# A hybrid decoder trunk on eight cores: matmul jobs, casts and one GpSimd split put at other steps of a hand-written order

## The chip, the cores and the metric

The kernel runs on all 8 cores of one Trainium2 chip. Each core computes one block of 128 rows of the output, from all rows before it, and the cores exchange nothing. The time of an execution is that of the slowest core, in device microseconds (us). Each core has TensorE (PE, matmuls), VectorE (DVE), ScalarE (ACT), GpSimd (POOL) and SyncE (SP, which only issues DMAs here). Each engine runs its own instruction stream in order, and semaphores are the only coupling between the streams.

## The reference

One layer: a normalised input is projected, three groups of heads work on parts of the projection, and their gated results are projected back; a gated embedding is added last.

```python
u = rmsnorm(h, norm_g)
z = u @ w_in                                   # 1024 x 1024 by 1024 x 5648
y_rg  = rglru(rg_x, ...) * silu(rg_gate)       # conv of 4 taps, two gates, a linear scan over time
y_fox = forgetting_attention(fq, fk, fv, ff) * silu(f_gate)   # 8 heads of 64, causal, with decay
y_ml  = mlstm(mq, mk, mv, mi, mf, mo) * silu(m_gate)          # 4 heads of 128, matrix memory by chunks of 128
h = h + concat(y_rg, y_fox, y_ml) @ w_out
gate = sigmoid(rmsnorm(h, ple_norm_g) @ w_ple_gate)
h = h + gate * (p @ w_ple)
```

## The kernel before

Every product is float32 in quality: an operand is split into a high part (ACT, or POOL for the core's own weights, rounds it) and a low part (DVE, or POOL, subtracts), and a "step" of TensorE (`step`, L470 to L472) is three matmuls of 128x128 by 128x512: high by high, low by high, high by low.

The order of each engine is written out by hand. TensorE goes through phases of 64 steps (`phase`): first the values of the attention, then phase 1 (input of the recurrence, `rg_step`), phases 2 and 3 (keys and values of the two pairs of mLSTM heads, 8 units of 8 steps, one unit per block of rows), phase 4 (keys of the attention), then a loop of 40 steps "beside" the attention heads (`beside`; 4 of the core's own weights, then 36 "tail" chunks) and a last part (transposes of h, ple, gate). Between the steps stand jobs, at places that dictionaries give (`extra`):

- Phase 1: `gate_sums` (L628 to L631), `gate_maxima`, `gate_spread` (L644 to L646), and `rg_gates(c, h)` (L604), which wait for DVE's chains `gates_logs`, `gates_weights` (from L1409), `gates_maxima`, `gates_exponents` (from L1433) and the conv taps (L1336).
- Phase 2: `four_transposes` (L660) of `tok`, which ACT writes (L1035) after its part of the recurrence; `own_k_transposes`, `own_scores`, `own_part`; `state(q, b)` (L757, L760), which adds block b to the matrix memory and needs `kw` of unit b + 1 (DVE, L1523).
- In phases 2 to 4 step k of a phase's first unit also waits for the low part of its weight chunk (`main_lo`, L1268). A unit's first step waits until the bank it writes has been read (`s_zx`, `s_mk`).
- Beside the heads: `scores(h)` (L688 to L690), the transposes of the probabilities (`probs_transposes`, L703), `fox_pair` (L720), `rg_gate_transposes` (step 13, L781), `fox_gate_transposes` (L790; its second call at step 28 waits for the fifth count of `s_fo`, DVE's `fox_gate(1)`, L1642 and L1644).

ACT and DVE have loops over the same step numbers: `HIGH_AT` and `LOW_AT` say at which place they round and subtract which tail chunk; other work (`gate_parts`, `maxima`, `probs_out`, `fox_gate`) stands at places given by `if i == ...`. At place i = 25 DVE runs `probs_out(5)`, `maxima(7)` and `y_low(2)` (L1552), then tail chunk 24; then 25, `probs_out(6)`, 26, 27, and at place 28 `fox_gate(1)`.

POOL splits the core's own weights in order: a CAST (L456) and a subtraction (L458) for each chunk. Its last four chunks (ple) wait first for a count of `s_sc`, the scores that are done. SP's ten late loads (`late`) wait for the same semaphore's count 8, except the first two.

Of the kernel before, what the change touches and what calls it, by code (L numbers as in the profile page):

```python
# [15 lines left out]
KD = D // P  # L16
HALF = 512
NB = S // P
OWN = NB - 1
# [9 lines left out]
FOX_H, FOX_D = 8, 64  # L29
# [16 lines left out]
N_TAIL = len(TAIL)  # L46
# [11 lines left out]

TAIL_LAST = {3: 1, KD + 3: 2}

HIGH_AT = {0: (2,), 1: (3,), 3: (4,), 4: (5,), 5: (6,), 6: (7,), 8: (8, 9), 10: (10,), 11: (11, 12), **{n - 1: (n,) for n in range(13, N_TAIL)}}
LOW_AT = {0: (2,), 1: (3,), 3: (4,), 4: (5,), 7: (6,), 8: (7,), 9: (8,), 10: (9,), 12: (10, 11), **{n + 1: (n,) for n in range(12, 26)},
          27: (26, 27), 28: (28,), 29: (29, 30), 30: (31,), **{n - 1: (n,) for n in range(32, N_TAIL)}}
OWN_STEPS = [("in", g, k) for g in range(4) for k in range(KD)] + [("in", 4, k) for k in range(4)]
# [95 lines left out]
def hybrid(nc, io):  # L160
    ctx = ExitStack()
    with ctx:
# [60 lines left out]
        tok = at("tok", [P, HALF], F32, RB + 4224 + 2 * KB)  # L223
# [117 lines left out]
        s_tr = sem("own_T_saved")  # L341
# [98 lines left out]
        @block.gpsimd  # L440
        def _(g):

            g.memset(wg[:, :, 2 * NG:].bitcast(F32), 0.0).then_inc(s_wg, 1)
            g.wait_ge(s_wg, 1)
            g.wait_ge(l_wg, 16)
            g.tensor_copy(wg[:, :, 0:NG], wg_raw[:, :, :]).then_inc(s_wg, 1)
            g.wait_ge(s_wg, 2)
            g.tensor_tensor(wg[:, :, NG:2 * NG], wg_raw[:, :, :], wg[:, :, 0:NG], ALU.subtract).then_inc(s_wg, 1)

            for j in range(len(OWN_STEPS)):  # L450
                i = j % OWN_RING
                g.wait_ge(l_own[i], 16 * (j // OWN_RING + 1))
                if j == O_PLE:

                    g.wait_ge(s_sc, 2)
                g.tensor_copy(own_h[i][:, :], own_raw[i][:, :]).then_inc(s_oh, 1)  # L456
                g.wait_ge(s_oh, j + 1)
                g.tensor_tensor(own_l[i][:, :], own_raw[i][:, :], own_h[i][:, :], ALU.subtract).then_inc(s_osp, 1)  # L458
            for n in LOW_POOL:
                g.wait_ge(s_lh, n + 1)  # L460
                g.tensor_tensor(late_l[n][:, :], late_raw[n][:, :], late_h[n][:, :], ALU.subtract).then_inc(s_lsp, 1)  # L461

        @block.tensor
        def _(pe):
# [168 lines left out]
            def gate_maxima():  # L633

                pe.wait_ge(s_gd, GD_WEIGHTS)
                tp(pV[0:96, 128:256], mxw[:, 0:96], ident)
                tp(pV[0:96, 256:384], mxw[:, ML_H:96 + ML_H], ident)
                tp(pV[0:96, 384:512], col_c[:, :], ident).then_inc(s_gs, 1)
# [154 lines left out]
            def phase(g, blocks, extra):  # L793
# [15 lines left out]
                18: [lambda: rg_gates(0, 0)],  # L809
                20: [lambda: rg_gates(0, 1)],  # L810
                22: [lambda: gate_columns()],
                35: [lambda: gate_sums()],
                43: [lambda: gate_maxima()],
                50: [lambda: rg_gates(1, 0)],
                54: [lambda: rg_gates(1, 1)],
                58: [lambda: gate_spread()],
            })

            before = [OWN] + list(range(OWN))
            extra = {  # L820
                7: [lambda: four_transposes(tok, [(s_ot, 1), (s_eb, 1)], s_mqt)],
                16: [lambda: rg_gates(2, 0)],
                20: [lambda: rg_gates(2, 1)],
                14: [lambda: own_k_transposes(0, (s_tr, 1))],
                18: [lambda: own_scores(0, (s_tr, 1))],
                23: [lambda: own_part(0, (s_oe, 1))],
                42: [lambda: rg_gates(3, 0)],
                48: [lambda: rg_gates(3, 1)],
                46: [lambda: q_transposes()],
            }  # L830
            for b in range(OWN - 1):
                extra.setdefault(KD * (b + 2) + 6, []).append(lambda b=b: state(0, b))
            phase(2, before, extra)

            extra = {
                3: [lambda: state(0, OWN - 1)],
                7: [lambda: inter(0, (s_qs, 2))],
                15: [lambda: own_k_transposes(1, (s_md, 2))],
                18: [lambda: own_scores(1, (s_tr, 1))],
                23: [lambda: own_part(1, (s_oe, 2))],  # L840
            }
            for b in range(OWN - 1):
# [37 lines left out]
            for m, (k, h) in enumerate(GATE):  # L880
                n = H_ORDER.index(k)
# [12 lines left out]
        def _(act):  # L894
# [294 lines left out]
            for i in range(N_BESIDE):  # L1189
                if i in (24, 31):  # L1190
                    r = i // 31
                    y_out((s_fo, 3 * r + 3), yh[1][:, 2 * r:2 * r + 2, :], fox_g[:, 2 * P * r:2 * P * (r + 1)])
                main_hi(*(N_MAIN + n for n in HIGH_AT.get(i, ())))
                if i in EARLY_AT:
                    late_hi(EARLY_AT[i])
                if i == 1:
                    keys_out(NB - 1)
                if i == 2:
                    nc.scalar.preload_act_table_set("exp_and_others")
                if i == 7:  # L1200
                    y_out((s_yt, 1), yh[2][:, :, :], pT[:, :])
                    probabilities(0)
                for h in range(FOX_H):
                    if i == PT1_AT[h] and h < FOX_H - 1:
                        probabilities(h + 1)
                    if i == PT0_AT[h]:
                        probs_out(h)
                if i in (PT1_AT[3], PT1_AT[6] + 1):
                    fox_gate_out(i // (PT1_AT[3] + 1))
                if i == 9:  # L1210
                    act.wait_ge(s_og, 2)
                    gate_parts((s_tu, 1), pA0, mg_t, fox_o)
                if i == 16:
                    act.wait_ge(s_og, 3)
                    gate_parts((s_tu, 2), pA1, fox_g, fox_o)
                if i == 15:
                    y_out((s_yr, 1), yh[0][:, :, :], y_rg[:, :, :].rearrange("p e t -> p (e t)"))
                if i == 21:
                    for h in range(2):
                        act.dma_start(x_own[h][:, :], io["x"][OWN, :, half(h)]).then_inc(l_xo, 16)  # L1220
                late_hi(*LATE_AT.get(i, ()))
# [27 lines left out]
        def _(dve):  # L1249
# [368 lines left out]
            for b in range(NB):  # L1618
                if b == 6:
                    dve.wait_ge(s_ot, 3)  # L1620
                    stt(mg_t[:, :], mg_t[:, :], 1.0, pO[:, :], ALU.add, ALU.mult).then_inc(s_og, 1)
                    dve.wait_ge(s_og, 1)
                    stt(ml_og[:, :], ml_og[:, :], 1.0, mg_t[:, :], ALU.add, ALU.mult).then_inc(s_og, 1)
                normalise(b + 1, FOX_K_BANK[b], eps_r[:, b:b + 1])
                if b:
                    keys_out(b - 1)
                if b == 2:
                    ml_sum(1)
                if b == 6:
                    ml_out(0)  # L1630
                if b == NB - 1:
                    ml_out(1)
                if b == 6:
                    dve.wait_ge(s_pTh, 1)
                    v.tensor_tensor(pT_l[:, :, :], pT_raw[:, :, :], pT_h[:, :, :], ALU.subtract).then_inc(s_pTl, 1)
                    main_lo(N_MAIN, N_MAIN + 1)
# [24 lines left out]
            for i in range(N_BESIDE):  # L1661
                if i == 1:
                    keys_out(NB - 1)
                for h in range(FOX_H):
                    if i == PT1_AT[h]:
                        probs_out(h)
                    if i == SCORES_AT[h]:
                        maxima(h)
                if i == 8:
                    y_low(0, yl[2][:, :, :], pT[:, :], yh[2][:, :, :])  # L1670
                if i == 10:
                    dve.wait_ge(s_ot, 5)
                    stt(mg_t[:, :], fox_o[:, :], 1.0, mg_t[:, :], ALU.add, ALU.mult).then_inc(s_og, 1)
                if i == 13:
                    y_flat = y_rg[:, :, :].rearrange("p c t -> p (c t)")
                    dve.wait_ge(s_rgt, 1)
                    stt(y_flat, y_flat, 0.5, pA0[:, :], ALU.mult, ALU.mult).then_inc(s_yr, 1)
                if i == 18:
                    dve.wait_ge(s_ot, 7)
                    stt(fox_g[:, :], fox_o[:, :], 1.0, fox_g[:, :], ALU.add, ALU.mult).then_inc(s_og, 1)  # L1680
                if i == 16:
                    y_low(1, yl[0][:, :, :], y_rg[:, :, :].rearrange("p e t -> p (e t)"), yh[0][:, :, :])
                if i in (19, 28):
                    dve.wait_ge(s_og, 4)
                    fox_gate(i // 28)
                if i in (23, 31):
                    fox_out(i // 31)
                if i in (25, 31):
                    r = i // 31
                    y_low(2 + r, yl[1][:, 2 * r:2 * r + 2, :], fox_g[:, 2 * P * r:2 * P * (r + 1)], yh[1][:, 2 * r:2 * r + 2, :])  # L1690
                main_lo(*(N_MAIN + n for n in LOW_AT.get(i, ())))
                if i in EARLY_AT:
                    late_lo(EARLY_AT[i])
# [99 lines left out]
```

## Time and profile before

| | |
|---|---|
| median of 3 runs | 391.56 us (389.82 to 392.28) |
| profiled execution | 389.27 us, span of its slowest core 387.4 us |
| spans of cores 0 to 7 | 387.4, 384.1, 384.3, 386.1, 386.9, 382.9, 382.8, 386.4 us |
| busy, slowest core | PE 94%, DVE 56%, ACT 50%, POOL 23% |

The rows below are from the profiled execution, core 0 unless another is named. Times are us from the span's start. A row of the timeline gives its start, the busy time, engine, line, operation, written tile and read tiles, shapes and a count where like instructions are merged, and in brackets the engine's idle time before it and what ended that. The ends of matmuls are modelled: consecutive ones overlap in the rows.

### The profile page before, as it was taken

To read this page: it belongs to the slowest core of one execution; us is meant where nothing else is said; L and a number is where in the kernel's file an instruction comes from. 1 tells how busy PE (TensorE), PEld (TensorE's weight loads), DVE (VectorE), ACT (ScalarE), POOL (GpSimd) and SP (SyncE) were. 2 spreads that over 40 slices of the span, in tenths; PEclk is the share of its full clock that TensorE was granted. 3 is DMA by queue.
4 is the path that set the end of the run, shared out by engine and by line. 5 is a ranking of instruction groups with operands and counts; after the bars stand their busy time and mean duration, and the time that the engine had idled before them with its cause. 6 is when DMAs were issued, how large, how long until landed. Compare 5 with 4: busy or idle time off the path is not lost.

```text
span 387.4 us, 4747 instructions; the slowest of 8 cores (382.8 to 387.4 us)
## 1 busy us (share of the span) xinstructions
PE 365.5 (94%) x1725; PEld 284.8 (74%) x1725; DVE 217.4 (56%) x387; ACT 194.5 (50%) x343; POOL 90.6 (23%) x91
## 2 busy tenths in 40 slices
PE   1999999999999999999899999999999889999895
PEld 0788887768767777876687888888888556767683
DVE  2753662625797923983751013433326899767675
ACT  3666662443928735647801003314226786665575
POOL 0000456711000064700000000365680063000220
PEclk9999999999999999999999999999999999999999
DMA  6999953301010122200500004521344974353951
GB/s 186 311 319 276 298 184 104 108 29 54 27 56 27 49 68 70 61 3 0 203 16 0 0 2 129 171 84 54 110 122 101 272 227 118 100 171 111 239 188 54
DMA packets 24135, 45.51 MB, mean 117 GB/s; under 512 B 2800, under 2 KB 3376, under 8 KB 24112
## 3 DMA queue, kind: packets, MB, share of 16 engines
q1 hardware_dynamic: 23408, 44.53, 38.4%
q10 hardware_dynamic: 704, 0.69, 0.7%
q8 instruction: 14, 0.23, 0.2%
q14 instruction: 9, 0.07, 0.1%
HBM read 44.64 MB, written 0.52 MB: 117 GB/s over the span
## 4 chain that ended last, share of the span: by engine, by line
PE 69%; DVE 14%; ACT 10%; DMA 3%; issue 2%; SPq 0%; ACTq 0%; DVEq 0%
PE pA L470 10%; PE pA L472 10%; PE pA L471 10%; PE pS L604 3%; DVE xc L1336 2%; DVE main_l L1268 2%; PE pO L470 2%; PE pO L472 2%; PE pO L471 2%; PE pT L703 2%; ACT main_h L907 2%; DMA late_raw<-in_w_gate 2%; DMA prm<-in_prm 2%; PE pCV L760 2%; PE pO L720 1%
## 5 line engine op out<-in xcount | busy, mean ns | idle before, releaser
L456 POOL CAST own_h<-own_raw 128x512 fp32r<-128x512 f32 x40 | 28.5, 712 | 218.0 <-DMA own_raw<-in_w_own 195.9
L470 PE MATMUL pA<-main_h,xh 128*128 128x512 f32 x188 | 78.4, 417 | 0.0
L472 PE MATMUL pA<-main_h,xl 128*128 128x512 f32 x188 | 73.6, 392 | 0.0
L471 PE MATMUL pA<-main_l,xh 128*128 128x512 f32 x188 | 73.3, 390 | 0.0
L1268 DVE TENSOR_TENSOR main_l<-main_raw,main_h 128x512 fp32r<-128x512 f32 x82 | 59.6, 762 | 7.9 <-ACT main_h L907 7.5
L458 POOL TENSOR_TENSOR own_l<-own_raw,own_h 128x512 fp32r<-128x512 f32 x40 | 56.0, 1400 | 3.2
L907 ACT ACTIVATE main_h<-main_raw 128x512 fp32r<-128x512 f32 x82 | 48.3, 624 | 9.9 <-DMA main_raw<-in_w_all 9.2
L472 PEld LDWEIGHTS pA<-main_h,xl 128*128 128x128 f32 x188 | 35.3, 188 | 7.8
L470 PEld LDWEIGHTS pA<-main_h,xh 128*128 128x128 f32 x188 | 35.3, 188 | 7.2 <-issue 1.0
L471 PEld LDWEIGHTS pA<-main_l,xh 128*128 128x128 f32 x188 | 35.4, 188 | 7.0 <-issue 1.0
L470 PE MATMUL pA<-xh,main_h 128*128 128x512 f32 x64 | 27.4, 428 | 0.0
L1523 DVE TENSOR_SCALAR kw<-pA,col_kw 128x128 f32<-128x128 f32 x28 | 8.5, 345 | 31.8 <-ACT vt L1080 31.7
L472 PE MATMUL pA<-xh,main_l 128*128 128x512 f32 x64 | 25.0, 391 | 0.0
L471 PE MATMUL pA<-xl,main_h 128*128 128x512 f32 x64 | 24.9, 390 | 0.0
L1336 DVE SCALAR_TENSOR_TENSOR xc<-zx,prm,xc 128x512 f32<-128x512 f32 (+3 forms) x24 | 23.3, 975 | 2.5 <-ACT xc L957 1.8
L1285 DVE SCALAR_TENSOR_TENSOR xl<-xraw,prm,xh 128x512 fp32r<-128x512 f32 x16 | 11.9, 751 | 21.8 <-ACT xh L915 21.4
L1080 ACT ACTIVATE vt<-pA,stat 128x256 f32<-128x256 f32 x16 | 7.5, 471 | 29.1 <-PE pA L472 29.0
L1488 DVE TENSOR_REDUCE hs<-sq 128x8 f32<-128x512 f32 x9 | 6.2, 684 | 27.6 <-ACT sq L1041 27.6
L915 ACT ACTIVATE xh<-xraw,prm 128x512 fp32r<-128x512 f32 x16 | 11.5, 722 | 15.8 <-DMA xraw<-in_xT 10.9
L461 POOL TENSOR_TENSOR late_l<-late_raw,late_h 128x512 fp32r<-128x512 f32 x4 | 5.3, 1318 | 46.0 <-ACT late_h L1187 46.0
L604 PE MATMUL pS<-xc,wad 128*128 128x512 f32 x32 | 15.1, 595 | 0.3 <-DVE xc L1336 0.3
L471 PEld LDWEIGHTS pA<-xl,main_h 128*128 128x128 f32 x64 | 12.0, 188 | 3.4 <-issue 1.2
(346 smaller groups left out, 703.8 us busy)
## 6 DMA issues: line engine op xcount, KB each, us to landing
main_raw<-in_w_all SPq DMA_DIRECT2D x40, 256.0 KB, 4.1
own_raw<-in_w_own SPq DMA_DIRECT2D x36, 256.0 KB, 2.6
main_raw<-in_w_out SPq DMA_DIRECT2D x24, 256.0 KB, 3.4
xraw<-in_xT SPq DMA_DIRECT2D x16, 256.0 KB, 8.0
xn<-in_x SPq DMA_DIRECT2D x8, 512.0 KB, 8.2
main_raw<-in_w_own SPq DMA_DIRECT2D x12, 256.0 KB, 5.4
late_raw<-in_w_gate SPq DMA_DIRECT2D x10, 256.0 KB, 7.3
main_raw<-in_w_gate SPq DMA_DIRECT2D x6, 256.0 KB, 9.4
```

Of the source, the lines that this page charges most:

```text
L456: g.tensor_copy(own_h[i][:, :], own_raw[i][:, :]).then_inc(s_oh, 1)
L458: g.tensor_tensor(own_l[i][:, :], own_raw[i][:, :], own_h[i][:, :], ALU.subtract).then_inc(s_osp, 1)
L470: mm(bank, st_h, mv_h, start=first, stop=False)
L471: mm(bank, st_h, mv_l, start=False, stop=False)
L472: return mm(bank, st_l, mv_h, start=False, stop=last)
L604: mm(pS[:, half(gate)], wad[:, gate, c, :], xc[c % 2][:, half(h)], start=True, stop=True).then_inc(s_rgp, 1)
L907: af(main_h[i][:, :], main_raw[i][:, :], ACT.Copy).then_inc(s_mh, 1)
L915: af(xh[:, k, half(h)], xraw[n][:, :], ACT.Identity, scale=prm[:, C_NG + k:C_NG + k + 1])\
L1268: v.tensor_tensor(main_l[i][:, :], main_raw[i][:, :], main_h[i][:, :], ALU.subtract).then_inc(s_msp, 1)
L1285: stt(xl[:, k, half(h)], xraw[n][:, :], prm[:, C_NG + k:C_NG + k + 1], xh[:, k, half(h)], ALU.mult, ALU.subtract).then_inc(s_xl, 1)
L1336: stt(xc[c % 2][:, lo:hi], zx[c % 3][:, lo - j:hi - j], prm[:, tap:tap + 1], xc[c % 2][:, lo:hi], ALU.mult, ALU.add).then_inc(s_cv, 1)
L1523: last = v.tensor_scalar(to[:, i, :], bank[:, i * CH:(i + 1) * CH], w, None, ALU.mult)
```

## The change

Places alone are changed; no operation is added or taken out.

- Phase 1: `gate_sums` from step 35 to 38, `gate_maxima` 43 to 46, `rg_gates(1, 1)` 54 to 57, `gate_spread` 58 to 60.
- Phase 2: `four_transposes` 7 to 10, `own_k_transposes` 14 to 15, `own_scores` 18 to 19, each `state(0, b)` four steps later (the last two now in phase 3, at steps 2 and 7). Phase 3: `inter(0)` 7 to 11, `own_k_transposes` 15 to 16, `own_scores` 18 to 19.
- The low parts of p (`pT_l`) and of the first two tail chunks: DVE does them after block 5 of phase 4 instead of after block 6.
- Beside the heads: ACT's first `gate_parts` from place 9 to 11 (behind `probs_out(0)`), DVE's product for it from 10 to 12 (behind `maxima(2)`); tail chunks 10 and 11 are rounded one place earlier, 12 one later, and the last one (35) one place earlier, ahead of the third late load's rounding.
- POOL's split of ple waits for the scores of all 8 heads, not of 2.

```diff
-HIGH_AT = {0: (2,), 1: (3,), 3: (4,), 4: (5,), 5: (6,), 6: (7,), 8: (8, 9), 10: (10,), 11: (11, 12), **{n - 1: (n,) for n in range(13, N_TAIL)}}
+HIGH_AT = {0: (2,), 1: (3,), 3: (4,), 4: (5,), 5: (6,), 6: (7,), 8: (8, 9), 9: (10,), 10: (11,), 12: (12, 13), **{n - 1: (n,) for n in range(14, N_TAIL - 1)}}
+HIGH_AT[N_TAIL - 3] += (N_TAIL - 1,)
...
                 if j == O_PLE:
 
-                    g.wait_ge(s_sc, 2)
+                    g.wait_ge(s_sc, FOX_H)
...
-                35: [lambda: gate_sums()],
-                43: [lambda: gate_maxima()],
+                38: [lambda: gate_sums()],
+                46: [lambda: gate_maxima()],
                 50: [lambda: rg_gates(1, 0)],
-                54: [lambda: rg_gates(1, 1)],
-                58: [lambda: gate_spread()],
+                57: [lambda: rg_gates(1, 1)],
+                60: [lambda: gate_spread()],
...
-                7: [lambda: four_transposes(tok, [(s_ot, 1), (s_eb, 1)], s_mqt)],
+                10: [lambda: four_transposes(tok, [(s_ot, 1), (s_eb, 1)], s_mqt)],
...
-                14: [lambda: own_k_transposes(0, (s_tr, 1))],
-                18: [lambda: own_scores(0, (s_tr, 1))],
+                15: [lambda: own_k_transposes(0, (s_tr, 1))],
+                19: [lambda: own_scores(0, (s_tr, 1))],
...
-            for b in range(OWN - 1):
-                extra.setdefault(KD * (b + 2) + 6, []).append(lambda b=b: state(0, b))
+            for b in range(OWN - 2):
+                extra.setdefault(KD * (b + 3) + 2, []).append(lambda b=b: state(0, b))
             phase(2, before, extra)
 
             extra = {
-                3: [lambda: state(0, OWN - 1)],
-                7: [lambda: inter(0, (s_qs, 2))],
-                15: [lambda: own_k_transposes(1, (s_md, 2))],
-                18: [lambda: own_scores(1, (s_tr, 1))],
+                2: [lambda: state(0, OWN - 2)],
+                7: [lambda: state(0, OWN - 1)],
+                11: [lambda: inter(0, (s_qs, 2))],
+                16: [lambda: own_k_transposes(1, (s_md, 2))],
+                19: [lambda: own_scores(1, (s_tr, 1))],
...
-                if i == 9:
+                if i == 11:
                     act.wait_ge(s_og, 2)
                     gate_parts((s_tu, 1), pA0, mg_t, fox_o)
...
-                if b == 6:
+                if b == 5:
                     dve.wait_ge(s_pTh, 1)
                     v.tensor_tensor(pT_l[:, :, :], pT_raw[:, :, :], pT_h[:, :, :], ALU.subtract).then_inc(s_pTl, 1)
                     main_lo(N_MAIN, N_MAIN + 1)
...
-                if i == 10:
+                if i == 12:
                     dve.wait_ge(s_ot, 5)
                     stt(mg_t[:, :], fox_o[:, :], 1.0, mg_t[:, :], ALU.add, ALU.mult).then_inc(s_og, 1)
```

## Rows read from the trace of the kernel before

**Rows 1.** Waits of PE: line, released by; us in total, times, longest

```profile
PE pCV L760 <- DVE kw L1523: 2.0, 3, 1.2
PE pA L470 <- DVE main_l L1268: 1.5, 1, 1.5
PE pT L703 <- ACT probsT L1093: 1.1, 1, 1.1
PE pS L674 <- DVE kn L1495: 0.8, 1, 0.8
PE pT L775 <- DVE ml_n L1580: 0.8, 1, 0.8
PE pT L660 <- ACT tok L1035: 0.7, 1, 0.7
...
PE pT L703 <- DVE probsT L1542: 0.7, 1, 0.7
```

**Rows 2.** Timeline of PE around `gate_sums` in phase 1

```profile
98.03 0.39 PE L471 MATMUL pA<-xl,main_h 128*128 128x512 f32 x1
98.25 0.39 PE L472 MATMUL pA<-xh,main_l 128*128 128x512 f32 x1
99.30 0.43 PE L628 MATMUL pCV<-gf,cst 128*128 128x64 f32 x2 [0.66 <-DVE gi L1403]
```

**Rows 3.** Timeline of DVE from `gate_sums` into phase 2

```profile
100.42 0.22 DVE L1409 SCALAR_TENSOR_TENSOR col_c<-pCV,gc 128x64 f32<-128x64 f32 x1 [0.37 <-PE pCV L631]
...
114.29 1.54 DVE L1336 SCALAR_TENSOR_TENSOR xc<-zx,prm,xc 128x512 f32<-128x512 f32 x2
...
124.44 0.68 DVE L1327 TENSOR_TENSOR zx<-pA,rstd_row 128x512 f32<-128x512 f32 x1
...
130.15 0.69 DVE L1268 TENSOR_TENSOR main_l<-main_raw,main_h 128x512 fp32r<-128x512 f32 x1 [0.39 <-ACT main_h L907]
```

**Rows 4.** Timeline of ACT, first and last of 20 rows, 0.4 us idle between them

```profile
117.05 0.69 ACT L968 ACTIVATE ra<-pS,prm 128x512 f32<-128x512 f32 x1 [3.18 <-PE pS L604]
...
131.05 0.67 ACT L1035 ACTIVATE tok<-pO,stat 128x512 f32<-128x512 f32 x1
```

**Rows 5.** Timeline of PE at the last state of phase 2

```profile
189.81 0.71 PE L760 MATMUL pCV<-vt,kw 128*128 128x130 f32 x4 [1.20 <-DVE kw L1523]
```

**Rows 6.** Timeline of DVE at the end of phase 4

```profile
294.33 0.69 DVE L1621 SCALAR_TENSOR_TENSOR mg_t<-mg_t,pO 128x512 f32<-128x512 f32 x1 [2.35 <-ACT mg_t L1164]
...
300.82 1.28 DVE L1268 TENSOR_TENSOR main_l<-main_raw,main_h 128x512 fp32r<-128x512 f32 x2
```

**Rows 7.** Timeline of ACT ahead of the first probabilities' copy

```profile
314.68 1.67 ACT L907 ACTIVATE main_h<-main_raw 128x512 fp32r<-128x512 f32 x3
```

**Rows 8.** Timelines of POOL and DVE during the split of ple

```profile
313.36 0.61 POOL L456 CAST own_h<-own_raw 128x512 fp32r<-128x512 f32 x1 [22.04 <-PE pCV L690]
...
316.44 1.60 POOL L458 TENSOR_TENSOR own_l<-own_raw,own_h 128x512 fp32r<-128x512 f32 x1
...
316.82 1.76 DVE L1268 TENSOR_TENSOR main_l<-main_raw,main_h 128x512 fp32r<-128x512 f32 x1
```

**Rows 9.** Timeline of DVE after the scores of the last head

```profile
349.45 1.23 DVE L1534 TENSOR_REDUCE fox_max<-pCV 128x1 f32<-128x1024 f32 x1 [1.25 <-PE pCV L690]
...
354.32 0.43 DVE L1644 SCALAR_TENSOR_TENSOR fox_o<-fox_g,fox_den 128x256 f32<-128x256 f32 x1
```

**Rows 10.** Timeline of PE at the second `fox_gate_transposes`

```profile
354.96 0.38 PE L790 MATMUL pS<-cst,fox_o 128*128 128x128 f32 x2
```

**Rows 11.** Windows, core 6, after its last matmul: us, busy times, PEclk, DMA share, GB/s

```profile
378.00:379.00 1.00, 0.14 (x1) 0.00 (x0) 0.89 (x3) 0.69 (x1) 0.00 (x0) 1.00 0.00 0
...
380.00:381.00 1.00, 0.00 (x0) 0.00 (x0) 0.32 (x1) 0.00 (x0) 0.00 (x0) 0.55 0.41 152
```

**Rows 12.** Timeline of PE at its start, first and last of twelve matmuls

```profile
8.64 1.19 PE L485 MATMUL pA<-main_h,xh 128*128 128x512 f32 x2 [8.64 <-ACT main_h L907]
...
13.46 0.59 PE L490 MATMUL pT<-main_l,xh 128*128 128x512 f32 x1
```

## The prediction

> **What bounds the kernel now.** TensorE is the busiest engine by far (table above), so I read first what it waits for. The list of its waits has one long one at the start, which the change does not touch, and eleven short ones, each at a place that the change moves or beside one: nine in [rows 1], one of 0.66 at `gate_sums` [rows 2] and a smaller one at `rg_gates(1, 1)`. Then I read the timeline of TensorE at each of them. Two matmuls of 512 columns start 0.23 us apart and show 0.39 of busy time [rows 2], so a step is 0.68, a matmul is due 0.23 after the start of the one before it, and a wait costs its idle time plus 0.16. All together they cost about 10 us; that is the most that the change can give. Last I read, in the timelines of DVE, ACT and POOL, what was late at each wait, and what stands behind it. "+0.8" below is a loss, "-0.8" a gain.
>
> **Gates of phase 1.** `gate_sums` was due at 98.25 + 0.23 = 98.48 and began at 99.30 [rows 2]: 0.82 lost. Three steps later it is due at 100.52 and waits for nothing: -0.8. But its result then comes 1.22 later on the clock, and DVE stood idle at L1409 for exactly that result [rows 3]. From there DVE has no idle time until the last conv tap, which ends at 115.83 [rows 3], so the taps end at 117.05. `rg_gates(1, 1)` moves by the same three steps, with the same work between: its wait stays as it was. ACT starts from that job and has 0.4 us idle until `tok` [rows 4], so `tok` comes at 131.72 + 1.22 = 132.95, and the rounding of weight chunk 23, just ahead of it, moves as much.
>
> TensorE now comes to this late work earlier. Old step 7 of phase 2 (ahead of it `four_transposes`, waiting 0.72 + 0.16 = 0.9 for `tok` [rows 1]) was due at 130.9, so step 0 at 130.9 - 7 x 0.68 = 126.1. New step 0 is due at 125.3 and must wait until DVE has read its bank, the row at 124.44, which ended at 125.12 [rows 3]. DVE reaches it about 0.9 later (1.22 less the 0.3 that it idled for `gate_spread`): 126.0, a new wait of +0.7. Step 7 is then due at 130.8, but the low part of chunk 23, begun at 130.15 as soon as ACT let it [rows 3], now ends at 132.06: +1.3. The core's own step behind it needs `tok` at 132.95, 0.2 after it is due: +0.2. `four_transposes` at step 10 finds `tok` ready: -0.9. Sum: -0.8 + 0.7 + 1.3 + 0.2 - 0.9 = **+0.5**. The waits are not removed; the chain through DVE and ACT starts 1.2 later and TensorE meets it at chunk 23. `own_k_transposes` and `own_scores` move one step with it and waited for nothing.
>
> **States.** Three states waited for `kw`: 2.0 + 3 x 0.16 = 2.5 [rows 1]; the last began at 189.81 after 1.2 + 0.16 [rows 5]. Four steps (2.7) later each finds it ready: -2.5. `kw` and its buffers come free for unit u + 2 in time, since unit u + 2 ends six steps behind the new place. But phase 3's first step waits for the same `kw` of unit 6, at 189.81. Without the waits it is due at 189.81 - 1.36 (this wait) - 0.76 (the middle one) + 2 x 0.68 + 0.46 (one more state now stands behind the last `rg_gates`) = 189.5: +0.3 to +0.4 stays. Sum **-2.1**. `inter(0)` four steps later delays DVE's `ml_sum(0)`, and with it the keys of the next pair, by 1.2; their first reader is five steps (3.4) behind, so nothing.
>
> **Low parts in an idle stretch.** DVE's two subtractions (1.28 [rows 6]) and `pT_l` (0.4) go into the 2.35 us that DVE idles ahead of L1621 [rows 6], after ACT has rounded; nothing else waits there. What stood behind them, the last block's norm, starts 1.3 earlier: the last transposes of keys wait no more (-0.8 - 0.16), and the product that `ml_y_transposes` needs is 1.3 earlier too, of which TensorE's own advance takes 1.0: -0.3. Sum **-1.3**.
>
> **First heads.** The copy of the first probabilities stood on ACT behind three roundings (1.67 [rows 7]) and two gate activations like `tok`'s (0.57 each start to start). One rounding and both activations go behind it, 1.7 in all, more than the 1.1 + 0.16 that TensorE waited [rows 1]; 0.15 is left: -1.1. The chunks that are now rounded earlier must have landed; if not, up to this 1.1 comes back. But `rg_gate_transposes` stays at step 13, and its input is now made on DVE behind `maxima(2)`: 0.3 from the last score to DVE, 1.23 for the maximum (as the last head's, below), 0.15, 0.69 for the product: 2.4 after `scores(2)`, when TensorE has one step (0.77) to do: +1.6. The wait for DVE's copy at step 16 (0.7 + 0.16 [rows 1]) goes, as DVE is free of the ple split: -0.8. Sum **-0.3**.
>
> **The ple split.** POOL's eight instructions ran from 313.36 [rows 8], when two heads' scores were there. A subtraction of POOL took 1.60 from 316.44, and DVE's subtraction that began inside it at 316.82 took 1.76 where it takes 0.64 alone [rows 6, 8]: it ended 0.54 after POOL's. Both its inputs are in SBUF; copies and maxima out of PSUM kept their time. The new place is behind the eighth head's scores, about 349.5 on the old clock. There DVE runs `maxima(7)` from 349.45, then `y_low`, two low parts, a copy, two low parts and `fox_gate(1)`, which ended at 354.75 [rows 9]; `fox_gate_transposes` began at 354.96 [rows 10]: 0.2 of slack. Six of these have both inputs in SBUF and now alternate with POOL's instructions. By the pattern of [rows 8] each ends 0.55 behind the POOL instruction that it meets: `y_low` +0.6, the two low parts behind a CAST and a subtraction +0.4 and +1.1, one of the next two +1.1, the product behind a CAST +0.3. With what follows, `fox_gate(1)` ends about 3.45 later, and TensorE waits **+3.25** at step 28. Bounds: 0, if DVE meets POOL in none of them; 4.5, if POOL takes the lead once more.
>
> The Trainium skill (SBUF — State Buffer, "Who interferes with whom") says that the two hold a shared port pair in turn, each for a whole instruction, and the other is blocked. By that, a low part would end its whole 0.64 behind POOL's, not 0.55, and the term would be 3.25 + 5 x 0.09 = 3.7; no row here shows the lock itself.
>
> **Tail.** The last chunk's low part was late by 1.5 + 0.16 [rows 1], because ACT waited for a late load ahead of rounding it. It is now rounded ahead of that wait. Late loads and their roundings still gate what follows, so I count -0.7 of 1.7, on this core; the core at 386.9 us has less of it.
>
> **Sum, core 0:** 0.5 - 2.1 - 1.3 - 0.3 + 3.25 - 0.7 = -0.65, so 386.7; a core at 386.9 without the tail's gain comes to about 387.0, and the slowest is what counts: -0.4 on a span of 387.4, or 388.9 for the profiled execution's 389.27. The median of the runs, 391.56, is 2.3 above that execution; the same -0.4 there gives **391.2**.
>
> **Rivals.** (a) *The split is hidden at its new place.* For it: POOL needs no result soon, and DVE idles 1.25 ahead of `maxima(7)`. Against: [rows 8] and a slack of only 0.2. It takes 3.25 off: 391.2 - 3.3 = 387.9. (b) *Slower: TensorE's clock falls in the wait at step 28.* After its last matmul, at about 378.1, core 6 shows the granted clock at 1.00 of 2.4 GHz, two microseconds later at 0.55 in a mean, so at 0.5 (1.2 GHz) for most of that window [rows 11]. An idle 3.25 can do the same. At the start the twelve matmuls from 8.64 to 13.46 are 0.43 apart, not 0.23 [rows 12]: 4.8 where 11 x 0.23 = 2.5 would do, so +2.3, 393.5. It decides from an idle time of about 2 us on; with 4.5 idle it would be 394.7. The Trainium skill (TensorE: Matmul & The Clock Gate, Part 1) has such a rule, that an idle array falls to the half clock; the end of core 6 agrees. (c) *States stay bound:* the `kw` chain is as late as before wherever it is read, and 1.2 of the 2.1 is lost at phase 3's first step: 392.4.
>
> **How the numbers follow.** Forecast 0.50, with its own range 389.9 to 392.6 (the lead of POOL, the tail on other cores, the roundings' loads); (a) 0.19; (b) 0.21; (c) 0.10. The range of 387.5 to 394.2 leaves out about 0.1 on each side: below it (a) with the tail's whole 1.7, above it (b) with the long wait. A measurement here tells about 1% (3.9 us) from no change. Faster than 387.6 needs (a) and more of the gates' or tail's terms: 0.13. Slower than 395.5 needs (b) with the long wait and a further loss: 0.06. Within 1%: 0.81.
>
> **What would show it.** Right: no wait at L628, but new ones at the first step of phase 2 and at chunk 23; none of L760's in phase 2; a wait of 1.6 at L781; POOL's split at about 349, DVE's low parts there at 1.2 to 1.8, and a wait of 3 or more at L790. Wrong: L790 without a wait (a), a granted clock of 0.5 behind it (b), or a wait at phase 3's first step of over 1 us (c). The forecast falls altogether if chunk 23's low part is in time, for then DVE and ACT were not bound by `gate_sums`.

## The result, and the profile after

The changed kernel is slower: a median of 395.75 us (395.58 to 398.33) against 390.69 us (389.56 to 392.28) for the kernel before in the same session, a ratio of 1.0148 [1.011, 1.0185]. The forecast was 391.2 us, about as before, with a range up to 394.2: the time lies above it. Medians here and below are of all executions of a kernel, in some kernels one or two in a slower state among them; every ratio leaves those out. The profiled execution took 395.58 us, with a span of 393.8 us on core 0 (the others 388.8 to 393.4); the execution of before, whose slowest core was core 0 too, had 387.4. The two differ by 6.4 us on that core, and that is what has to be found.

First the waits of TensorE but the one at the start, core 0 of the changed kernel (line and what released it; us in total, times, longest). Lines have moved by one or two against the kernel before: L471 to L473 are the three matmuls of a step, L605 is `rg_gates`, L761 the state, L782 and L791 the transposes of the gates of the first and of the last heads.

```profile
PE pA L471 <- DVE zx L1329: 3.5, 2, 3.2
PE pS L791 <- DVE fox_o L1646: 2.3, 1, 2.3
PE pCV L761 <- DVE kw L1525: 1.6, 1, 1.6
PE pA L782 <- DVE mg_t L1675: 1.4, 1, 1.4
PE pA L471 <- DVE main_l L1270: 0.8, 1, 0.8
PE pT L704 <- DVE probsT L1544: 0.6, 1, 0.6
PE pT L776 <- DVE ml_n L1582: 0.5, 1, 0.5
PE pA L471 <- DVE kw L1525: 0.3, 1, 0.3
```

Against [rows 1] the short waits are gone: no `gate_sums`, no `tok`, none of the states of phase 2, no `kn`, no ACT copy, no `main_l` of 1.5. Two of over 2 us have come. The one of 2.3 is, with the 0.6 at L704, the forecast one. The one of 3.2, for `zx`, is at a place that the forecast never looked at. This is TensorE there (start, busy time, line, tiles, shape, count, and in brackets the idle time before it):

```profile
115.94 0.39 PE L473 MATMUL pA<-xh,main_l 128*128 128x512 f32 x1
119.54 0.50 PE L471 MATMUL pA<-xh,main_h 128*128 128x512 f32 x1 [3.21 <-DVE zx L1329]
...
120.56 3.35 PE L605 MATMUL pS<-xc,wad 128*128 128x512 f32 x4
123.18 0.96 PE L471 MATMUL pA<-xh,main_h 128*128 128x512 f32 x1
```

119.54 is step 56 of phase 1, the first step of unit 7: it overwrites a bank and so waits until DVE has made `zx` out of it, `rg_input(5)`. DVE in the same stretch of the changed kernel:

```profile
101.67 0.22 DVE L1411 SCALAR_TENSOR_TENSOR col_c<-pCV,gc 128x64 f32<-128x64 f32 x1 [1.61 <-PE pCV L632]
...
114.75 2.33 DVE L1338 SCALAR_TENSOR_TENSOR xc<-zx,prm,xc 128x512 f32<-128x512 f32 x3
117.00 1.89 DVE L1270 TENSOR_TENSOR main_l<-main_raw,main_h 128x512 fp32r<-128x512 f32 x3
118.80 0.68 DVE L1329 TENSOR_TENSOR zx<-pA,rstd_row 128x512 f32<-128x512 f32 x1
```

As forecast, DVE idles 1.61 where it idled 0.37, starts 1.25 later than in [rows 3], and does not pause again. But the first step that waits for this late chain is not in phase 2: it is step 56, whose `zx` stands on DVE behind the conv taps and three low parts. In the kernel before the same places look like this (TensorE, then DVE):

```profile
115.88 1.98 PE L604 MATMUL pS<-xc,wad 128*128 128x512 f32 x4 [0.32 <-DVE xc L1336]
117.30 0.79 PE L470 MATMUL pA<-xh,main_h 128*128 128x512 f32 x1
...
119.08 0.39 PE L470 MATMUL pA<-xh,main_h 128*128 128x512 f32 x1
```

```profile
117.55 0.68 DVE L1327 TENSOR_TENSOR zx<-pA,rstd_row 128x512 f32<-128x512 f32 x1
```

`rg_gates(1, 1)` stood two steps ahead of step 56 and took 1.42, after a wait of 0.32 + 0.16. Step 56 began at 119.08, 0.85 after `zx` was ready (118.23). The change takes from the work ahead of step 56 the wait at `gate_sums` (0.82), that wait (0.48) and `rg_gates(1, 1)` itself (1.42, now behind it): 2.72. And `zx` is 1.25 later. 0.85 - 2.72 - 1.25 = -3.1, near the 3.21 of the trace.

Behind it, and behind the wait at step 28, TensorE's granted clock (the figure behind the busy times of the five engines; then DMA share and GB/s) falls to the lower of its two levels, 1.2 of 2.4 GHz: 0.51 in the mean of the first window below, 0.61 in the second, which holds some of the higher level too. Windows of the changed kernel, core 0:

```profile
120.00:123.40 3.40, 3.40 (x8) 1.70 (x6) 0.60 (x2) 0.69 (x1) 0.00 (x0) 0.51 0.00 0
...
361.50:365.80 4.30, 4.30 (x15) 3.20 (x15) 3.92 (x5) 1.42 (x3) 1.03 (x1) 0.61 0.08 10
```

In the first, the four matmuls of `rg_gates(1, 1)` take 2.62 from the first's start to the step behind them (120.56 to 123.18), where they took 1.42. The fall behind step 56 was seen on all 8 cores, the one behind step 28 on cores 0, 2, 4, 5 and 6. On core 1, whose wait at step 28 was the same 2.3 and ended at 358.12, it did not come:

```profile
358.18:362.48 4.30, 4.30 (x41) 3.58 (x43) 4.04 (x5) 1.42 (x3) 1.03 (x1) 1.00 0.39 116
```

That gives its price: from the second `fox_gate_transposes` to the first transposes of h core 1 takes 11.05 us, cores 0 and 4 12.63 and 12.61. So one fall costs 1.6 there.

Core 0's 6.4 us by stages, from the starts of the same matmuls in both traces:

| stage of core 0 | before | after | difference |
|---|---|---|---|
| start to `gate_columns` | 87.83 | 87.97 | +0.1 |
| to the last step of phase 1 | 37.63 | 41.49 | +3.9 |
| to the first step of phase 2 | 0.68 | 1.18 | +0.5 |
| to the first step of phase 3 | 65.62 | 63.60 | -2.0 |
| to its step 16 | 12.07 | 12.54 | +0.5 |
| to the first step of phase 4 | 37.36 | 37.46 | +0.1 |
| to its step 48 | 46.86 | 48.68 | +1.8 |
| to `ml_y_transposes` | 18.35 | 17.07 | -1.3 |
| to the fifth group of the probabilities' transposes | 19.99 | 19.68 | -0.3 |
| to the second `fox_gate_transposes` | 28.57 | 31.77 | +3.2 |
| to the first transposes of h | 12.80 | 12.63 | -0.2 |
| to the end | 19.63 | 19.72 | +0.1 |

The +1.8 in phase 4 is the wait of 1.55 for `kw` in the list above. It is 0 to 0.6 on the other cores of this kernel, and in the kernel before it also differs from core to core (0.66 on core 1, none on core 0). Behind it is a late load: DVE makes this `kw` behind six low parts, and ACT's rounding for one of them waited for its weights. ACT and DVE, core 0 of the changed kernel:

```profile
246.75 0.63 ACT L909 ACTIVATE main_h<-main_raw 128x512 fp32r<-128x512 f32 x1 [2.01 <-DMA main_raw<-in_w_all]
247.41 0.69 DVE L1270 TENSOR_TENSOR main_l<-main_raw,main_h 128x512 fp32r<-128x512 f32 x1 [1.95 <-ACT main_h L909]
```

So these 1.8 belong to this core in this execution; whether the change has a part in when that load lands was not tried.

### The profile page after: what moved, and what is told of

It reads as the page before. It is cut to its first block and busy times, and to the rows that moved or that the text cites. A ratio compares the mean times of both kernels' runs of the same rounds, so it can differ in the third digit from the quotient of the medians.

```text
span 393.8 us, 4747 instructions; the slowest of 8 cores (388.8 to 393.8 us)
## 1 busy us (share of the span) xinstructions
PE 369.4 (94%) x1725; PEld 286.7 (73%) x1725; DVE 216.2 (55%) x387; ACT 194.0 (49%) x343; POOL 92.2 (23%) x91
## 5 line engine op out<-in xcount | busy, mean ns | idle before, releaser
L457 POOL CAST own_h<-own_raw 128x512 fp32r<-128x512 f32 x40 | 29.5, 738 | 255.9 <-DMA own_raw<-in_w_own 198.9
L471 PE MATMUL pA<-main_h,xh 128*128 128x512 f32 x188 | 78.3, 416 | 1.5 <-DVE main_l L1270 0.8
L473 PE MATMUL pA<-main_h,xl 128*128 128x512 f32 x188 | 73.7, 392 | 0.0
L471 PEld LDWEIGHTS pA<-main_h,xh 128*128 128x128 f32 x188 | 35.3, 188 | 9.4 <-DVE main_l L1270 2.9
L473 PEld LDWEIGHTS pA<-main_h,xl 128*128 128x128 f32 x188 | 35.3, 188 | 7.8
L471 PE MATMUL pA<-xh,main_h 128*128 128x512 f32 x64 | 27.7, 433 | 3.2 <-DVE zx L1329 3.2
L473 PE MATMUL pA<-xh,main_l 128*128 128x512 f32 x64 | 25.3, 395 | 0.0
L471 PEld LDWEIGHTS pA<-xh,main_h 128*128 128x128 f32 x64 | 12.2, 190 | 7.6 <-DVE zx L1329 3.6
L605 PE MATMUL pS<-xc,wad 128*128 128x512 f32 x32 | 16.5, 642 | 0.0
```

The source lines that it names most:

```text
L471: mm(bank, st_h, mv_h, start=first, stop=False)
L473: return mm(bank, st_l, mv_h, start=False, stop=last)
L605: mm(pS[:, half(gate)], wad[:, gate, c, :], xc[c % 2][:, half(h)], start=True, stop=True).then_inc(s_rgp, 1)
```

## The experiments

**Each of the two suspects taken back.** Three kernels: the four jobs of phase 1 back at their old steps; the split of ple back behind two heads' scores; both. All else stays as changed.

```diff
-                38: [lambda: gate_sums()],
-                46: [lambda: gate_maxima()],
+                35: [lambda: gate_sums()],
+                43: [lambda: gate_maxima()],
...
-                57: [lambda: rg_gates(1, 1)],
-                60: [lambda: gate_spread()],
+                54: [lambda: rg_gates(1, 1)],
+                58: [lambda: gate_spread()],
```

> The changed kernel with the four gate jobs of phase 1 back at steps 35, 43, 54 and 58; all else as changed. Theory A (the loss sits in two places: a new wait of 3.2 us at step 56 of phase 1, for a bank that DVE reads late, with the half clock behind it, and the ple split's 3.2 us with a half clock behind that): the first goes, 0.8 at gate_sums and 0.5 at rg_gates(1, 1) come back, some 4.4 us less than the changed kernel, 391 us. Rival B (DVE and ACT are simply 1.2 us late from gate_sums on, so 1.2 is all that undoing it gives): 394.5 us. Rival C (the ple split is the whole loss): 395.7 us, as changed.

Measured 390.03 us, ratio to the kernel before 0.9999 [0.9973, 1.0026]. The waits for `zx` and for chunk 23 are gone, and `gate_columns` to phase 1's last step is back at 37.5 to 37.7 on every core. The wait at step 28 stays 2.30, and now the clock falls behind it on all 8 cores. Windows of this kernel, core 1:

```profile
352.20:355.40 3.20, 3.20 (x11) 2.16 (x9) 3.13 (x5) 0.94 (x2) 0.14 (x1) 0.56 0.29 89
```

```diff
-                    g.wait_ge(s_sc, FOX_H)
+                    g.wait_ge(s_sc, 2)
```

> The changed kernel with POOL's split of ple waiting for 2 heads' scores again; all else as changed. Theory A: the waits of 0.6 and 2.3 us at steps 28 go, with the half clock behind them where a core has it (1.6 us), and up to 1 us comes back beside the first heads: 392 us. Rival B: no matter, 395.7 us. Rival C: the whole loss goes, 390.7 us or less.

Measured 390.67 us, 1.0002 [0.9965, 1.0039]. The wait of 3.2 for `zx` stays, with the half clock behind it on 7 of 8 cores; step 28 does not wait, and 28.57 is back for the stretch ahead of it. Core 5, the one without the fall, takes 39.87 from `gate_columns` to phase 1's last step, five others 41.2 to 41.5: this fall costs 1.3 to 1.7. Cores 2 and 7, with a longer low stretch, take 42.6 to 42.8.

> Both undone: the four gate jobs at their old steps and the ple split behind 2 heads' scores; states, transposes, low parts and the heads' places as changed. Theory A: the two losses add, so both gains do: 387 us, 3.5 below the kernel before. Rival D (the two waits share one cause, the half clock, so that the second undo gives little): 390 us.

Measured 386.05 us, 0.9885 [0.9821, 0.995]: without the two, the rest of the change is a gain of about 4.5 us. All its waits of TensorE (core 0) but the one at the start:

```profile
PE pA L782 <- DVE mg_t L1675: 1.5, 1, 1.5
PE pCV L629 <- DVE gi L1405: 0.6, 1, 0.6
PE pT L776 <- DVE ml_n L1582: 0.5, 1, 0.5
PE pS L605 <- DVE xc L1338: 0.4, 1, 0.4
PE pA L471 <- DVE kw L1525: 0.3, 1, 0.3
```

So the two moves cost 4.0 and 4.6 us by the medians (390.03 and 390.67 less 386.05), and both together 9.7 (395.75, of the session before, less 386.05): each is a cause of its own.

**The missed reader, alone.** The changed kernel with one call on DVE put elsewhere: `rg_input(5)` ahead of `gates_maxima` instead of behind the taps and the low parts.

```diff
+            rg_input(5)
             gates_maxima()
             rg_conv(1, 1)
             main_lo(*range(KD + 10, KD + 13))
-            rg_input(5)
```

> The changed kernel, gate jobs at their new steps, but DVE reads the bank of unit 5 (rg_input(5)) right behind its first scan, ahead of gates_maxima and the conv taps, not behind them. Theory A: no wait at step 56 and no half clock there; the taps come 0.7 later, so rg_gates(1, 1) at step 57 waits about 1.1 and the next phase's first step and chunk 23 some 0.5 more each than forecast: 392 us. Rival B (it is the lateness of the chain, not the place of this one read): no gain, 395.7 us.

Measured 391.0 us, 1.003 [1.0003, 1.0058]. Step 56 no longer waits, and the clock stays up there. DVE and TensorE, core 0:

```profile
109.00 0.68 DVE L1329 TENSOR_TENSOR zx<-pA,rstd_row 128x512 f32<-128x512 f32 x1
```

```profile
114.07 1.98 PE L605 MATMUL pS<-xc,wad 128*128 128x512 f32 x4 [0.73 <-DVE xc L1338]
```

The rest of the chain is then near what the forecast had: waits of 0.7 at `rg_gates(1, 1)` and of 0.3 and 0.8 at phase 2's first step and at chunk 23. From `gate_columns` to phase 2's first step the core takes 38.5, before 38.3. The wait at step 28, and the fall behind it on five cores, are as in the changed kernel. One call is worth 4.8 us of the changed kernel by the medians of two sessions (395.75 to 391.0), 4.6 by the two ratios; this shows that the wait for `rg_input(5)`, with its clock, is the cause in phase 1, and not the three steps of `gate_sums` as such.

**The gates alone, in the kernel before.** Only the four jobs' steps are changed.

> The kernel before with nothing but the four gate jobs of phase 1 at their new steps (38, 46, 57, 60). Theory A: the wait of 3.2 us at step 56 with the half clock, 0.5 at the next phase's first step, and four_transposes, still at step 7, waits 1 us longer for tok: 5.4 us above the kernel before, 395.9 us. Rival F (the step that the forecast gave: 1.2 us of lateness, worth about 1.4 with four_transposes at step 7): 392 us.

Measured 396.06 us, 1.0144 [1.0083, 1.0206]. The same wait comes without any other part of the change, with the half clock behind it on all cores. Two of its waits, core 0:

```profile
PE pA L470 <- DVE zx L1327: 3.5, 2, 3.2
...
PE pT L660 <- ACT tok L1035: 1.7, 1, 1.7
```

With `four_transposes` still at step 7, `tok` is 1.0 later than in [rows 1]; the change's step 10 hid that. The time is not the gates' alone: core 7, the slowest of the profiled execution (398.01 us), also waits 2.97 for a tail chunk's low part, behind a late load and with the half clock after it. Two of the other executions took 394.9 and 395.0.

**How much idle time lets the clock fall.** The changed kernel with `gate_sums` at step 36, so that the wait is shorter.

```diff
-                38: [lambda: gate_sums()],
+                36: [lambda: gate_sums()],
```

> The changed kernel with gate_sums at step 36 and not 38; the other gate jobs stay at 46, 57 and 60. DVE's chain then starts no later than before. Theory A: gate_sums loses 0.1 to 0.2, the wait at step 56 is 1.2 shorter, about 2 us, because rg_gates(1, 1) still stands behind step 56; with so short a wait the half clock may stay away: 393 us, or 394.7 if it falls. Rival B (all of the wait is the chain's lateness): no wait at step 56, 391.5 us.

Measured 393.88 us, 1.0101 [1.0029, 1.0174]. The wait at step 56 is 2.04 to 2.09 on all cores, yet the clock fell on six of them and not on cores 0 and 6. From `gate_columns` to phase 1's last step those two take 38.7 and 38.6, the six 40.3 to 40.4: about 1.7 for the fall. Windows of 3 us from just behind the wait, core 0 and then core 1:

```profile
115.10:118.10 3.00, 3.00 (x10) 1.82 (x11) 1.25 (x3) 1.02 (x2) 0.00 (x0) 1.00 0.00 0
```

```profile
117.70:120.70 3.00, 3.00 (x6) 1.59 (x7) 0.85 (x2) 0.35 (x1) 0.00 (x0) 0.64 0.00 0
```

**The split alone, and the split later.** First the kernel before with only the split's new place (`s_sc` 8).

> The kernel before with nothing but POOL's split of ple waiting for 8 heads' scores. Theory A: DVE is free beside the first heads, so the wait of 0.7 + 0.16 at L703 goes; waits of 0.6 and 2.3 us come at step 28, with the half clock (1.6 us more) on most cores; the tail's wait of 1.5 on some cores goes: 3 to 4 us above the kernel before. Rival E (eight instructions cost the same wherever they stand, so nothing is lost by moving them): within 1 us of the kernel before.

Measured 395.55 us, 1.013 [1.0055, 1.0204], 5.5 above the kernel before where 3 to 4 were expected. Core by core the stretch to step 28's transposes takes 31.76 to 31.80 (28.57 before), and 0.8 is given back at step 16's copy, which waits no more. The clock fell behind step 28 on cores 1 to 5. Windows of core 0 and of core 3 behind the same wait of 2.30:

```profile
354.30:357.30 3.00, 3.00 (x21) 2.28 (x21) 3.00 (x4) 1.42 (x3) 0.85 (x1) 1.00 0.28 86
```

```profile
359.10:362.30 3.20, 3.20 (x13) 2.59 (x12) 2.55 (x4) 1.42 (x3) 0.78 (x1) 0.56 0.17 48
372.00:389.00 17.00, 17.00 (x70) 13.87 (x68) 11.58 (x22) 11.80 (x25) 2.95 (x3) 0.82 0.52 115
```

Cores 2 and 3 also have a lower mean clock near the end (second row of core 3), where they take 16.8 and 16.9 us and the other cores 15.0. On core 2 no wait stands ahead of it, so it is not this effect, and its cause stays open; these two cores set the time of that execution, so some 1.8 of its length are not the split's. In two of the other three executions a core or two also have a mean clock of 0.98, so the median may overstate the split.

Then the split one place further, with the gates as before: behind `fox_gate(1)` on DVE (`s_fo` 5), so that step 28 can't wait for it.

```diff
-                    g.wait_ge(s_sc, FOX_H)
+                    g.wait_ge(s_fo, 5)
```

> The gate jobs of phase 1 at their old steps, all else as changed, but POOL's split of ple waits for the fifth count of s_fo, so it begins when fox_gate(1) is done, not before it. Theory A (the loss at step 28 comes from DVE meeting POOL's instructions between the last scores and fox_gate(1), and from the half clock behind that wait): no wait at step 28, no half clock, some 4.7 us less than with the split at 8 heads' scores (390.0), 385.4 us. Rival E (POOL's eight instructions cost DVE, and so TensorE, the same 3 us wherever they stand in the heads' part): 388 us or more, with the wait at fox_out(1) or at the last tail chunks.

Measured 388.5 us, 0.995 [0.992, 0.998], against 390.03 with the split behind the scores (386.05 with it at its old place). So rival E's figure came, not theory A's 385.4. Step 28 does not wait and the clock does not fall on any core, but four tail chunks now wait for their low parts. TensorE's waits and DVE, core 1:

```profile
PE pA L471 <- DVE main_l L1270: 2.4, 4, 0.7
```

```profile
356.72 6.17 DVE L1270 TENSOR_TENSOR main_l<-main_raw,main_h 128x512 fp32r<-128x512 f32 x4
```

Four subtractions take 6.17, 1.54 each, where one takes 0.64 alone [rows 6]. The stretch from step 28 to h takes 14.6 where 11.0 is its time without a fall: the meeting of the two engines still costs 3.6 on TensorE, most of it in these four waits (2.4 + 4 x 0.16), and only the fall is saved.

**A version that joins the gains.** `gate_sums` at 36, `gate_maxima` at 43, `rg_gates(1, 1)` at 55, `gate_spread` at 58, `rg_input(5)` ahead of the three low parts, the product of the first gates ahead of `maxima(2)`, `ml_y_transposes` at step 7 instead of 6, the split behind two heads. Part of its edit:

```diff
-            extra = {6: [lambda: ml_y_transposes()], ...
+            extra = {7: [lambda: ml_y_transposes()], ...
...
+            rg_input(5)
             main_lo(*range(KD + 10, KD + 13))
-            rg_input(5)
...
+                if i == 12:
+                    dve.wait_ge(s_ot, 5)
+                    stt(mg_t[:, :], fox_o[:, :], 1.0, mg_t[:, :], ALU.add, ALU.mult).then_inc(s_og, 1)
                 for h in range(FOX_H):
```

> The changed kernel with gate_sums at step 36, gate_maxima 43, rg_gates(1, 1) 55, gate_spread 58; DVE reads unit 5 (rg_input(5)) ahead of the three low parts that stood before it; the gate product of place 12 stands ahead of maxima(2), not behind; ml_y_transposes at step 7; ple's split behind 2 heads' scores. Theory A: against the version with both undone (386.05) 0.7 and 0.5 at gate_sums and rg_gates(1, 1), 1.6 at rg_gate_transposes, 0.6 at ml_y_transposes: 382.7 us. Rival G (what is taken off at one place comes back at the next, since DVE's chains set the pace there): 385 us or more.

Measured 386.21 us, 0.9879 [0.9826, 0.9933], no better than the kernel with the two moves undone: rival G's figure, not theory A's 382.7. The 1.4 at L782 and the 0.5 at `ml_y_transposes` are gone, and other waits stand in their place (core 0; 0.50 at chunk 23, 1.09 at the step where `ml_y_transposes` stood, 0.44 at a tail chunk):

```profile
PE pA L471 <- DVE main_l L1270: 2.0, 3, 1.1
```

The last kernel has one of these edits alone, on top of the two moves undone: the product ahead of `maxima(2)` (the second part of the diff above).

> The version with both undone (gate jobs at their old steps, split behind 2 heads' scores), and the gate product of place 12 on DVE ahead of maxima(2), not behind it. Theory A: the wait of 1.5 to 1.7 us at rg_gate_transposes goes; maxima(2) waits for nothing new, but the maxima and the low parts behind it stand up to 0.7 later: 0.7 to 1.6 below 386.05. Rival G (the wait comes back at the next low part or the next transposes): within 0.5 of it.

Measured 385.87 us, 0.9867 [0.9757, 0.9977], against 386.05 and 0.9885 without it: 0.2 us less by the medians, 0.7 by the ratios, and their intervals overlap, so no gain is shown. The wait of 1.5 at L782 is gone; 0.44 for a low part at the next tail chunk and 0.55 at step 16's copy have come, since DVE does the maximum later and all behind it too. Of the 1.7 that stood there, 0.7 is gained in that stretch (11.91 to 11.19 on core 0); in the time of the slowest core it is not clear of the noise.

## Why the prediction was wrong, point by point

**The step that failed** is in the gates of phase 1: "TensorE now comes to this late work earlier", where phase 2's first step, chunk 23 and `tok` were worked out as its readers, and "`rg_gates(1, 1)` moves by the same three steps, with the same work between: its wait stays as it was". The delay of DVE was right (forecast 1.22, measured 1.25). But a delayed chain is paid at its first reader. Step 56 has such a wait, is ahead of all the places that were looked at, and lost 1.42 us of cover when `rg_gates(1, 1)` moved from ahead of it to behind it. The job's own wait did not stay; it vanished, as TensorE had already waited. Term by term: `gate_sums` -0.8 as forecast; `rg_gates(1, 1)` -0.5 instead of 0; step 56 +3.4 (3.21 + 0.16) instead of 0; the half clock behind it about +1.8 on core 0 (what is left of that stage's 3.9); phase 2's first step +0.5 (forecast 0.7); chunk 23 +1.0 (1.3); `tok` -0.9 as forecast, and the step ahead of it did not wait (0.2). Sum +4.5, not +0.5. The experiment that moves only `rg_input(5)` takes the error away and leaves what the forecast had.

**States**: forecast -2.1, measured -1.6 on core 0 (-2.0 and +0.5 in the table's two rows, less the 0.1 that chunk 23 and `tok` leave in the first). The wait at phase 3's first step came as worked out, 0.35, so rival (c) falls.

**Low parts in an idle stretch**: forecast -1.3, measured -1.3, with the 0.5 left at L776.

**First heads**: forecast -0.3, measured -0.3, with the new wait of 1.41 at L782 in place of ACT's 1.1 [rows 1]. With the split back at its old place there is no gain here at all (11.91 against 11.93 from the first to the fifth group of the probabilities' transposes, 11.61 in the changed kernel): the -0.8 at step 16's copy belongs to the split's move, as its reason in the forecast said.

**The ple split**: forecast +3.25, measured +3.2. It shows in two waits, not one: 0.58 + 0.16 at the copy of the probabilities (L704) and 2.29 + 0.16 at L791. POOL and DVE in the changed kernel, core 0:

```profile
354.73 0.81 POOL L457 CAST own_h<-own_raw 128x512 fp32r<-128x512 f32 x1
355.62 1.60 POOL L459 TENSOR_TENSOR own_l<-own_raw,own_h 128x512 fp32r<-128x512 f32 x1
357.17 1.07 POOL L457 CAST own_h<-own_raw 128x512 fp32r<-128x512 f32 x1
358.32 1.77 POOL L459 TENSOR_TENSOR own_l<-own_raw,own_h 128x512 fp32r<-128x512 f32 x1
360.04 1.07 POOL L457 CAST own_h<-own_raw 128x512 fp32r<-128x512 f32 x1
```

```profile
354.03 1.03 DVE L1554 TENSOR_TENSOR yl<-fox_g,yh 128x256 fp32r<-128x256 f32 x1
354.99 2.78 DVE L1270 TENSOR_TENSOR main_l<-main_raw,main_h 128x512 fp32r<-128x512 f32 x2
357.69 0.68 DVE L1544 COPY probsT<-pT 128x512 f32<-128x512 f32 x1
358.29 2.35 DVE L1270 TENSOR_TENSOR main_l<-main_raw,main_h 128x512 fp32r<-128x512 f32 x2
...
360.76 0.63 DVE L1646 SCALAR_TENSOR_TENSOR fox_o<-fox_g,fox_den 128x256 f32<-128x256 f32 x1
```

Both pairs of low parts end 0.55 behind a subtraction of POOL (357.77 and 357.22; 360.64 and 360.09), as [rows 8] had it, and the copy out of PSUM keeps its 0.68. Rival (a), a hidden split, falls. Between POOL's split and these instructions of DVE stands no semaphore: semaphores are not all that couples these two engines here. The Trainium skill (SBUF — State Buffer, "Who interferes with whom") says that one of the two holds the shared ports and the other is blocked; the forecast had worked out 3.7 for that. The rows agree that such instructions hardly overlap and that the copy goes free, but the measured 3.2 and the 0.55 decide for the row's figure.

**Tail**: the wait of 1.5 [rows 1] is gone on core 0, -1.7, where -0.7 was counted. It is not seen in the table, because core 0 lost 1.6 in the same stretch to the clock.

**Rival (b), the clock falls at step 28**, was given 0.21 and came, on 5 of 8 cores and, in the kernel with the gates undone, on all; the likeliest case should have held it. Its price was too high for this kernel, 1.6 instead of 2.3: it was taken from the 4.8 us of low clock at the start [rows 12], and here the rows at the lower level last 3.4 (362.4 to 365.9 on core 0). Where the low stretch is longer, as on cores 0, 1 and 6 of the kernel with `rg_input(5)` early, the stretch to h takes 13.6 to 13.8, so 2.6 to 2.7 more than 11.05. With the missed wait at step 56 there were two such places, not one. On core 0 the terms now add up: 4.5 - 1.6 - 1.3 - 0.3 + 3.2 - 1.7 + 1.6 (clock at step 28) + 1.8 (`kw` in phase 4) + 0.3 (start, rest) = 6.5, measured 6.4.

**The bound** of "about 10 us" was one of gains alone. The range left out that a change of places, which takes no work out, can turn a slack of 0.85 into a wait of 3.2; a list of the waits of before does not show slacks.

## What to carry to other kernels

When a job is moved on a full engine, list every wait of that engine between the old place and the new one, those that cost nothing before too: each had a slack, and that slack shrinks by the moved job's own time, by each wait that vanishes ahead of it, and by what its result is late. A wait of about 2 us on TensorE is dearer than its length here, as the clock behind it may halve for a while (about 1.6 us each here, more on some cores); several short waits of 0.7 did not do this, nor did any single one of 1.3 to 1.7 in these traces. Work of POOL that disturbs DVE is best put where DVE has slack for the whole of it: one place further it cost 3.6 instead of 3.2, and behind the second head it cost 0.8 in the kernel before.

## What the runs showed of the hardware that was not expected

The same wait has two outcomes. With 2.30 idle at step 28 the granted clock fell on 5 of 8 cores in the changed kernel, in the one with the split alone and in the one with `rg_input(5)` early, on 7 of 8 with `gate_sums` at 36, and on 8 of 8 with the gates undone; with 2.04 to 2.09 at step 56 it fell on 6 of 8, with 3.2 on 7 or 8 of 8. One wait of 2.49 for `kw`, on core 7 of the kernel with the split alone, was not followed by a fall. So a cost of 1.6 us can come or not from core to core in one execution, and the slowest core decides the time. In some cores the low stretch was about twice as long: in the changed kernel, cores 4 to 6 took 42.7 to 42.8 us instead of 41.5 from `gate_columns` to phase 1's end. The Trainium skill (TensorE: Matmul & The Clock Gate, Part 1) says that an idle array falls to the half clock; the rows agree with that where it fell, behind waits of 2.0 us and more, and show that the same wait can pass without a fall.

A subtraction of DVE that meets POOL's ends 0.55 behind the POOL instruction when it is 512 columns wide, and 0.27 behind it at 256 columns (`y_low`, 355.06, behind a subtraction of POOL from 353.50 that took 1.29).
